# The last rows of a mixture-of-experts layer: count read early, three tiles summed by TensorE, gain applied before the root

## The diff under test

TensorE's and VectorE's programs read the overflow count ahead of the 16 pairs instead of behind them. The identity product that adds `acc` is made for tiles 0, 1 and 2, that of tile 0 ahead of the branch; tile 3 is scattered first and added by VectorE. The order of the tiles at the end is 0, 3, 1, 2. VectorE multiplies by `g2p` before the root is known, and then multiplies by the root and adds the residual in one operation; GpSimd adds no residual.

```diff
@@ -338,6 +339,8 @@
             return i if i < 4 else i % 2
 
         SMALL = 16 * 7
+
+        END_TURN = (0, 3, 1, 2)
 
 
         @block.sync
@@ -412,8 +415,8 @@
                             for i in range(12):
                                 sp.wait_ge(slot_used[i], r * PAIRS + p)
                                 load_half(i, p)
-            for ti in (0, 2, 1, 3):
-                sp.wait_ge(end_ready[ti // (NT // 2)], ti % (NT // 2) + 1)
+            for n, ti in enumerate(END_TURN):
+                sp.wait_ge(end_ready, n + 1)
                 sp.dma_start(out[0, ti * P:(ti + 1) * P, :], acc[:, ti, :]).then_inc(outs, 16)
             sp.wait_ge(outs, 16 * NT)
 
@@ -807,24 +810,37 @@
 
             pe.wait_ge(parts_ready, NT)
 
-            def one_round(it0):
-                gather(it0)
+            def pairs_of(it0):
+
                 with pe.Fori(0, PAIRS - 1) as p:
                     expert_pair(it0 + p)
                 expert_pair(it0 + PAIRS - 1, more=False)
 
-            one_round(0)
+            def sums(ti, closing=False):
+
+                for n in range(2):
+                    mm(PS[:, 2 * ti + n, :], ident, acc[:, ti, n * CHUNK:(n + 1) * CHUNK],
+                       start=not closing, stop=closing)
+
+            gather(0)
+            pe.wait_ge(route_ready, 1)
             fullest = pe.value_load(cmax[0:1, 0:1], min_val=0, max_val=SEQ)
+            pairs_of(0)
+            sums(0)
             with pe.If(fullest > CAP):
+                sums(0, closing=True)
                 with pe.Fori(1, ROUNDS) as r:
                     with pe.If(fullest > r * CAP):
-                        one_round(r * PAIRS)
-
-            for n in range(2):
-                mm(PS[:, n, :], ident, acc[:, 0, n * CHUNK:(n + 1) * CHUNK], start=True, stop=False)
+                        gather(r * PAIRS)
+                        pairs_of(r * PAIRS)
+                pe.wait_ge(last_split, 2)
+                sums(0)
             pe.wait_ge(last_split, 1)
-            for s in range(8):
-                scatter(s, s, last_scat, start=s >= 2)
+            for ti in (3, 0, 1, 2):
+                if ti in (1, 2):
+                    sums(ti)
+                for s in (2 * ti, 2 * ti + 1):
+                    scatter(s, s, last_scat, start=ti == 3)
 
 
         @block.scalar
@@ -1067,14 +1083,15 @@
                 with act.Fori(1, ROUNDS) as r:
                     with act.If(fullest > r * CAP):
                         one_round(r * PAIRS)
-            for ti in range(NT):
-                if ti:
-                    act.wait_ge(final_added, ti)
-                    act.wait_ge(end_sq, ti)
+            for n, ti in enumerate(END_TURN):
+                if n:
+                    act.wait_ge(end_sq, n)
+                if ti == 3:
+                    act.wait_ge(final_added, 1)
                 else:
-                    act.wait_ge(last_scat, 2)
-                fn(end_junk[:, :], acc[:, ti, :] if ti else both(0), ACT.Square,
-                   accum_out=ss[:, S_END + ti:S_END + ti + 1]).then_inc(end_sq, 1)
+                    act.wait_ge(last_scat, max(4, 2 * (n + 1)))
+                fn(end_junk[:, :], acc[:, ti, :] if ti == 3 else both(ti), ACT.Square,
+                   accum_out=ss[:, S_END + n:S_END + n + 1]).then_inc(end_sq, 1)
 
 
         @block.vector
@@ -1429,11 +1446,7 @@
                               ALU.subtract)
                 last.then_inc(y_split, 1)
 
-            def one_round(it0, first=False):
-                match(0)
-                if first:
-                    expert_weights()
-                    dve.wait_ge(zeroed, 4)
+            def one_round(it0):
                 weigh(0, it0)
                 xT_lower(it0)
                 with dve.Fori(0, PAIRS - 1) as p:
@@ -1441,8 +1454,13 @@
                 expert_pair(PAIRS - 1, it0 + PAIRS - 1, more=False)
 
             dve.wait_ge(shifted, 1)
-            one_round(0, first=True)
+            match(0)
+            expert_weights()
+            dve.wait_ge(route_ready, 1)
             fullest = dve.value_load(cmax[0:1, 0:1], min_val=0, max_val=SEQ)
+            dve.wait_ge(zeroed, 4)
+            one_round(0)
+            cp(bss[:, 1:2], bss[:, 1:2]).then_inc(last_split, 1)
             with dve.If(fullest > CAP):
                 with dve.Fori(1, ROUNDS) as r:
                     with dve.If(fullest > r * CAP):
@@ -1452,33 +1470,48 @@
                         dve.wait_ge(shifted, r + 1)
                         dve.wait_ge(gx_done, r * 2 * PAIRS)
                         dve.wait_ge(MW_ready, r * PAIRS)
+                        match(0)
                         one_round(r * PAIRS)
-
-            cp(bss[:, 1:2], bss[:, 1:2]).then_inc(last_split, 1)
-
-            def last_rows(ti):
-                dve.wait_ge(last_scat, 2 * (ti + 1))
-                tt(acc[:, ti, :], both(ti), acc[:, ti, :], ALU.add).then_inc(final_added, 1)
-
-            def scale(ti):
-
-                dve.wait_ge(end_rstd, ti + 1)
-                V_.scalar_tensor_tensor(out=acc[:, ti, :], in0=acc[:, ti, :] if ti else both(0),
-                                        scalar=rstd[:, S_END + ti:S_END + ti + 1], in1=g2p[:, :],
-                                        op0=ALU.mult, op1=ALU.mult).then_inc(end_scaled, 1)
-
-            def add_residual(ti):
-                dve.wait_ge(end_scaled, ti + 1)
-                tt(acc[:, ti, :], acc[:, ti, :], x1[:, ti, :], ALU.add).then_inc(end_ready[1], 1)
-
-            last_rows(1)
-            scale(0)
-            last_rows(2)
-            last_rows(3)
-            scale(1)
-            for ti in (2, 3):
-                scale(ti)
-                add_residual(ti)
+                dve.wait_ge(last_split, 1)
+                cp(bss[:, 1:2], bss[:, 1:2]).then_inc(last_split, 1)
+
+            def add_last():
+
+                dve.wait_ge(last_scat, 2)
+                tt(acc[:, 3, :], both(3), acc[:, 3, :], ALU.add).then_inc(final_added, 1)
+
+            def gained(n):
+
+                return last_rows[:, :] if END_TURN[n] == 3 else acc[:, END_TURN[n], :]
+
+            def by_gain(n):
+
+                ti = END_TURN[n]
+                if ti == 3:
+                    dve.wait_ge(final_added, 1)
+                else:
+                    dve.wait_ge(end_sq, n + 1)
+                tt(gained(n), acc[:, ti, :] if ti == 3 else both(ti), g2p[:, :], ALU.mult).then_inc(end_scaled, 1)
+
+            def finish(n, done):
+
+                ti = END_TURN[n]
+                dve.wait_ge(end_rstd, n + 1)
+                dve.wait_ge(end_scaled, done)
+                if ti == 3:
+                    dve.wait_ge(end_sq, n + 1)
+                V_.scalar_tensor_tensor(out=acc[:, ti, :], in0=gained(n), scalar=rstd[:, S_END + n:S_END + n + 1],
+                                        in1=x1[:, ti, :], op0=ALU.mult, op1=ALU.add).then_inc(end_ready, 1)
+
+            add_last()
+            by_gain(1)
+            by_gain(0)
+            finish(0, 2)
+            finish(1, 1)
+            by_gain(2)
+            finish(2, 3)
+            by_gain(3)
+            finish(3, 4)
 
 
         @block.gpsimd
@@ -1525,13 +1558,9 @@
             pool.wait_ge(h2t_done, NT)
             G.memset(yH[:, :].bitcast(F32), 0.0).then_inc(zeroed, 1)
             G.memset(yL[:, :].bitcast(F32), 0.0).then_inc(y_split, 1)
-            for tiles in ((0, 1), (2, 3)):
-                for ti in tiles:
-                    pool.wait_ge(end_sq, ti + 1)
-                    inverse_root(D, ss, ms, rstd, S_END + ti, S_END + ti + 1, end_rstd)
-                ti = tiles[0] // 2
-                pool.wait_ge(end_scaled, ti + 1)
-                G.tensor_tensor(acc[:, ti, :], acc[:, ti, :], x1[:, ti, :], ALU.add).then_inc(end_ready[0], 1)
+            for n in range(NT):
+                pool.wait_ge(end_sq, n + 1)
+                inverse_root(D, ss, ms, rstd, S_END + n, S_END + n + 1, end_rstd)
```

More of the change, by code:

```diff
@@ L159, in backbone_layer @@
     M = at("M", [P, NT, 2, CAP], BF16, 126 * KB)
+    last_rows = at("last_rows", [P, D], F32, 112 * KB)
     yH = at("yH", [P, D], F32R, 184 * KB)
@@ L270, in backbone_layer @@
             "yH_ready", "y_split", "shifted", "end_sq", "end_rstd", "end_scaled"))
-        end_ready = [sem("end_first_ready"), sem("end_second_ready")]
+        end_ready = sem("end_ready")
         final_added, y_half, bmod_in, sum_ready, ta_ready, ctx_in, xtx_out, xtc_out = map(sem, (
```

## The program it belongs to

```python
def rms_norm(x, g):
    xf = x.astype(jnp.float32)
    y = xf * lax.rsqrt(jnp.mean(xf * xf, axis=-1, keepdims=True) + EPS)
    return (y * g.astype(jnp.float32)).astype(x.dtype)
...
        hx = rms_norm(x, ffn_pre_norm[l]) * (1 + sc2) + sh2
        fx = hierarchical_moe(hx, w_group[l], b_group[l], w_router[l], b_router[l],
                              w_gate[l], w_up[l], w_down[l])
        x = x + g2 * rms_norm(fx, ffn_post_norm[l])
    return x
```

## Baseline

| what | us |
|---|---|
| time, median of 3 (lowest, highest) | 969.12 (968.78, 970.6) |
| the profiled execution's own time | 966.69 |
| its span | 964.5 |
| TensorE busy in the span | 890.4 |
| last expert product ends | 938.16 |
| last scatter matmuls, sixteen, begin and end | 942.96, 947.89 |
| last VectorE operation ends | 961.14 |

### Its profile

One profiled execution on the slowest core, in us unless ns is written; L12 is line 12 of the kernel. 1 busy time (PEld: TensorE's weight loads), 2 busy tenths in 40 slices (PEclk: granted clock), 3 DMA queues, 4 the chain that ended last, 5 costly groups with the idle time before them and its releaser, 6 DMA issues.

```text
span 964.5 us, 13866 instructions
## 1 busy us (share of the span) xinstructions
PE 890.4 (92%) x5299; PEld 470.0 (49%) x5299; DVE 411.3 (43%) x748; ACT 256.4 (27%) x532; POOL 44.6 (5%) x59
## 2 busy tenths in 40 slices
PE   3799999979999999949999999999999999999982
PEld 1443644645566644535555455544555355544531
DVE  0414614666687714363344243332344243333335
ACT  2421311366656533421110111011111111011101
POOL 0001101100000001140000000000000000000004
PEclk9999999999999999968999999999999999999996
DMA  9973414310000072075999999999999999999942
GB/s 325 389 283 128 174 48 158 151 41 1 2 1 1 1 263 85 1 259 194 358 392 393 397 397 391 392 397 397 392 391 397 397 393 390 397 397 393 390 193 87
DMA packets 109096, 246.73 MB, mean 256 GB/s; under 512 B 8404, under 2 KB 8572, under 8 KB 109064
## 3 DMA queue, kind: packets, MB, share of 16 engines
q1 hardware_dynamic: 105664, 244.36, 67.6%
q10 hardware_dynamic: 3400, 1.94, 0.7%
HBM read 244.18 MB, written 2.10 MB: 255 GB/s over the span
## 4 chain that ended last, share of the span: by engine, by line
PE 88%; DVE 3%; DMA 3%; ACT 3%; issue 2%; POOL 1%; SPq 0%; POOLq 0%; ACTq 0%; DVEq 0%
PE PS L745 23%; PE PS L801 12%; PE PS L516 10%; PE PS L721 9%; PE PS L657 6%; PE PS L609 4%; PE PS L733 4%; PE PS L734 3%; PE PS L593 3%; DMA mslot<-in_w_mod 3%; PE PS L436 2%; PE PS L574 2%; ACT Pb L972 2%; PE PS L595 1%; PE PS L438 1%
## 5 line engine op out<-in xcount | busy, mean ns | idle before, releaser
L745 PE MATMUL PS<-slot,xT 128*64 128x512 f32 x1024 | 226.2, 594 | 0.0
L745 PEld LDWEIGHTS PS<-slot,xT 128*64 128x64 f32 x1024 | 71.9, 137 | 142.1 <-issue 142.0
L1413 DVE TENSOR_TENSOR acc<-PS,acc 128x512 f32<-128x512 f32 x128 | 79.4, 683 | 99.6 <-PE PS L734 99.6
L801 PE MATMUL PS<-slot,hidT 128*64 128x512 f32 x512 | 113.4, 595 | 0.8 <-DVE hidT L1423 0.8
L516 PE MATMUL PS<-win,hT 128*128 128x512 f32 (+1 forms) x256 | 100.7, 542 | 0.0
L721 PE MATMUL PS<-M,xparts 128*128 128x128 bf16 x1536 | 93.3, 222 | 1.5 <-DVE M L1387 1.5
L1042 ACT ACTIVATE xT<-PS,modcol 128x128 f32<-128x128 f32 x64 | 24.1, 456 | 260.8 <-PE PS L721 260.8
L721 PEld LDWEIGHTS PS<-M,xparts 128*128 128x128 bf16 x1536 | 89.4, 99 | 5.8 <-issue 5.6
L516 PEld LDWEIGHTS PS<-win,hT 128*128 128x128 f32 x256 | 47.0, 190 | 43.4 <-issue 41.9
L801 PEld LDWEIGHTS PS<-slot,hidT 128*64 128x64 f32 x512 | 35.3, 137 | 66.5 <-issue 64.0
L1428 DVE TENSOR_TENSOR yL<-PS,yH 128x512 fp32r<-128x512 f32 x32 | 22.1, 692 | 102.2 <-ACT yH L1055 100.5
(11 more groups left out here) (202 smaller groups left out, 938.6 us busy)
## 6 DMA issues: line engine op xcount, KB each, us to landing
slot<-in_w_gate SPq DMA_DIRECT2D x128, 512.0 KB, 11.4
slot<-in_w_up SPq DMA_DIRECT2D x128, 512.0 KB, 11.5
slot<-in_w_down SPq DMA_DIRECT2D x64, 1024.0 KB, 12.2
mslot<-in_w_mod SPq DMA_DIRECT2D x12, 2048.0 KB, 9.1
win<-in_w_in SPq DMA_DIRECT2D x3, 2048.0 KB, 20.3
wout<-in_w_out SPq DMA_DIRECT2D x1, 4096.0 KB, 14.1
xin<-in_x SPq DMA_DIRECT2D x1, 2048.0 KB, 14.7
x<-in_x SPq DMA_DIRECT2D x1, 2048.0 KB, 7.9
```

Source lines behind the costliest of these rows:

```text
L745: last = mm(PS[CAP * e:CAP * (e + 1), 3 + m, :], xT[:, k, CAP * e:CAP * (e + 1)], slot[j][:, e, k % 4, :], start=(k == 0), stop=(k == KD - 1))
L801: last = mm(PS[CAP * e:CAP * (e + 1), 6 + n, :], hidT[:, f, CAP * e:CAP * (e + 1)], down_slot(4 + f // 2)[:, e, f % 2, n * 512:(n + 1) * 512],
L1413: tt(a, PS[:, (5, 6, 7, 0, 1, 5, 6, 7)[s], :], a, ALU.add).then_inc(acc_added, 1)
```

## Expected

The last 26 us were taken as a serial end. VectorE ends at 942.5 + 11.3 + 1.5 = 955.3 instead of 961.14; less 0.3, about 5.5 us are saved: 963.4 us, range 960.6 to 965.8.

## Measured

Change in run time: -0.97%.

The kernel after takes 958.59 us (median of 4 runs, 957.02 to 959.83), beside 968.95 us for the kernel before in the same comparison; the ratio is 0.9903, 95% interval 0.9885 to 0.992. The change saves 1%, 8 to 11 us. The two profiled executions, 966.69 and 957.92 us, have spans of 964.5 and 955.7 us, so 8.8 us can be followed in the traces; the medians are 10.4 us apart.

A forecast was written before the change was run, and what follows sets the result against it.

The forecast's parts named there:

- the two places of the gain: In the serial end: tile 3 whole at about 942.5 us, and VectorE's nine operations taking 11.3 us.
- part of TensorE's 2.44 us of standstill stays behind the branch: TensorE after the last expert product: some idle time was expected to remain, with tile 3 whole at about 942.5 us.
- two roots cannot be ready in time: At the end, a GpSimd root step stretches to 1.53 us beside VectorE; 1.5 us of stalls were added.
- VectorE's start: After the last expert product, tile 3 whole at about 942.5 us instead of VectorE's start at 946.10.
- VectorE's work: At the end, nine VectorE operations (one add, four gains, four of root with residual) at 1.25 us: 11.3 us.
- The cause named for the old 15.04 us: VectorE's end before the change: a scaling took 3.35 us while a GpSimd residual add ran, against 1.22 to 1.23 alone.
- The early read: Count read ahead of the pairs: costs VectorE nothing, as it idled 1.99 us; TensorE's own read may cost 0.3 us.
- The way to the other side: Register held through the loop, or read ahead, costs TensorE 0.5 us in each of 15 passes: 971 us; slower 0.03.
- The store: The last store, after VectorE's work, stays as long as it was.

## Review

### Why the prediction was wrong

The prediction said 963.4 us, with a range of 960.6 to 965.8; 958.6 us was measured. The direction and the two places of the gain were right, TensorE's start of the write-back and VectorE's closing work. Two terms of the sum failed, and both made the gain too small: that part of TensorE's 2.44 us of standstill stays behind the branch, of which nothing stayed, and that two roots cannot be ready in time, for which 1.5 us of stalls were added and none came. 5.5 us were forecast, and the traces show 8.8 (964.5 to 955.7 us of span). The missing 3.3 us are 1.5 of start, 1.5 of stalls and 0.3 of the store. The sum itself gives 969.12 - 5.54 = 963.6 us instead of 963.4, which decides nothing. The medians are 10.4 us apart, and the 1.6 us beyond the two traces are not explained.

The main causes of the measured outcome are two, nearly equal. TensorE's standstill behind the last expert product vanished, which by itself moves VectorE's start by 3.4 us. And VectorE's closing work shrank from 15.04 to 11.25 us, as no large GpSimd add runs beside it and it never waits for a root.

- **VectorE's start, sized too small.** The prediction kept a part of TensorE's 2.44 us of standstill behind the branch and moved VectorE's start by 3.6 us, from 946.10 to 942.5. Counted from the end of the last product it moved by 5.06 us, from 7.94 to 2.88. The step that failed is that a part of the 2.44 us stays: none stayed. With four matmuls added to the rounds that are never run, and nothing else changed in the kernel before, the standstill vanished too, the clock behind it stayed at 1.00 (2.4 GHz) instead of 0.50 (1.2 GHz), and VectorE began 3.38 us earlier (7.94 to 4.56 us behind the last product; time 964.8 against 968.4 us). So neither the early read nor the earlier sums is needed to remove it: a change of the skipped code suffices, by its place or its length. As far as that did it in the kernel after, this part of the gain is luck, since nothing in the change aims at it. With the sums of tile 0 put behind the branch again in the kernel after, the code lies about where it did before; the standstill was back with 2.38 us, and the time was 963.5 us. With the late read put back it stayed away (959.75 us). The change adds six float32 matmuls to TensorE's code ahead of the jump's target (two sums ahead of the branch, four in the skipped rounds), by an estimate about 24 engine instructions, as the traces show two loads and two matmul records for each; the four that did it alone are about 16.
- **The other 1.68 us of the start** (4.56 to 2.88). 0.92 of it is TensorE's scatter: it waits for a copy of VectorE's that stood behind a read and a branch and now stands ahead of both (the scatter begins 1.48 instead of 2.40 us behind the last product), and 0.76 is that VectorE begins when one tile is written instead of two.
- **VectorE's work.** 11.3 us for nine operations were forecast, and 11.25 us measured. The cause named for the old 15.04 us was right: with one GpSimd add more in the kernel after, beside VectorE's last operation and nothing else changed, that operation took 2.55 instead of 1.28 us. In the kernel before two scalings are stretched so, to 2.13 and 3.35 us. The second began at 956.53 us, beside a GpSimd add that began at 956.47. The first, with the GpSimd add beside it and the first wait for a root, is this:

```profile
949.39 2.35 POOL L1534 TENSOR_TENSOR acc<-acc,x 128x1024 f32<-128x1024 f32 x1
950.70 2.13 DVE L1466 SCALAR_TENSOR_TENSOR acc<-acc,rstd,g2p 128x1024 f32<-128x1024 f32 x1
...
953.54 1.28 DVE L1466 SCALAR_TENSOR_TENSOR acc<-acc,rstd,g2p 128x1024 f32<-128x1024 f32 x1 [0.71 <-POOL rstd L1496]
```

The two lose 2.92 us against 1.28 each, and waits for roots 0.71 + 0.44 = 1.15 us more; together that is a little more than the 3.79 us saved, as neighbouring operations overlap slightly in the rows.
- **Stalls for the roots, the second step that failed.** 1.5 us were added because a root's step takes up to 1.5 us beside VectorE, and so two roots could not be ready in time. It still takes 1.46 and 1.39 us, but VectorE never waits: with the gain taken in first there is always an operation between the square and the root's use, and the late roots are ready 0.84 us ahead of it. With the old way of norm and residual put back alone the kernel took 963.9 us; VectorE then waited 4.9 us for roots and needed 15.34 us for only seven operations, 4.09 us more than in the kernel after.
- **The early read.** 0.3 us were forecast for TensorE. The last product ends 0.38 us later, but 0.21 us of that is there already at the first gather. Between the end of that gather and the first product lie 0.11 to 0.15 us in the five traces with the early read, and none or 0.01 us in the three with the late one, so about 0.13 us is the read's. VectorE's read disappeared in idle time, as forecast. The way to the other side that the prediction named, 0.5 us more in each of 15 passes, did not come: from the first gather's beginning to the last product's end TensorE takes 503.68 to 503.85 us with the late read and 503.82 to 504.10 with the early one.
- **The store** was taken as unchanged; it became 0.33 us shorter (3.36 to 3.03), and no run looked into it.

The terms as measured: 5.06 + 3.79 + 0.33 - 0.38 = 8.8 us. What stays open is whether the sums ahead of the branch would remove the standstill by themselves. In the kernel after, 54 more matmuls that never run brought no standstill (960.0 us), which fits that, but fits as well that the code lay well again. That the gap is a fetch of code is argued from its place and from its vanishing with unexecuted code, and not shown; the trace shows it only as "issue".

### What to carry to other kernels

A standstill marked "issue" within a few instructions of a taken branch is to be tested first by adding or removing unexecuted code in the skipped body: it is a small edit, and in the kernel before four matmuls that never run brought 3.6 us. The converse holds for reading results: in a kernel such as this one, a change that moves code on an engine with a late branch may win or lose some 3.5 us that have nothing to do with its idea. At a serial end, count what each engine waits for: an operation that needs no root put between the square and the root's use was worth more here than having fewer operations (11.25 us for nine against 15.34 for seven), and a helper engine's large add delayed both VectorE beside it and the small root behind it, whose square had been ready for 3 us. Two runs of different kernels are compared from a point that both reach with the same work: here up to 2 us of their difference lay ahead of it.

### What the runs showed of the hardware

- Unexecuted code changes the time: four float32 matmuls in a branch that isn't taken removed 2.44 us of standstill on TensorE and, with the clock, moved VectorE's start by 3.38 us. In the traces the standstill came one matmul record behind the branch where about no code was added ahead of the target (2.44 and 2.38 us), and was absent with about 16, 24 and 240 instructions more, all three estimates from four records a matmul (of these, only the kernel with 16 more has the sums of tile 0 still behind the branch).
- The 2.44 us of standstill cost about 1 us more behind it (3.38 in all), where the clock was low: the granted clock behind it was 0.50 and 0.51, the 1.2 GHz level, for some 3 us, against 1.00 in the kernels without it.
- VectorE's pass over the branch cost more than its late register read: the copy behind both came after 0.82 us of "issue", behind the read alone after 0.24 us, and behind neither at once.
- A VectorE operation with two operands in SBUF that ran into a GpSimd add of 128x1024 float32 ended 1.07 to 1.09 us behind the end of that add in all six cases (2.12 to 3.35 us long instead of 1.23 to 1.28), as if it had been held until then. One with an operand in PSUM kept its 1.21 us.
- GpSimd is held in turn: the small steps of a root that took 1.39 to 1.53 us instead of 0.55 ended 0.40 or 0.41 us behind the end of the VectorE operation with two SBUF operands beside them.
